# The first routing with the scores of either half of the tokens side by side, and the router's logits made with tokens stationary

### Which function is being tuned?

```python
# h2: [1024, 1024] tokens, E = 16 experts, each of capacity 128
probs = softmax(h2 @ w_router, axis=experts)
gates, idx = top_k(probs.T, 128)               # for each expert: its best tokens
xs = h2[idx]                                   # gathered rows
ye = (silu(xs @ w_gate) * (xs @ w_up)) @ w_down
out = zeros.at[idx].add(ye * gates[..., None])
```

### Which lines change?

The probabilities are laid out with 32 partitions for each half of the tokens (16 used, 16 filled with zeros), 512 tokens along the row, so that a round works on 64 partitions of 512 elements. The sixteen rounds stay, since all 128 best could lie in one half. That leaves two descending lists for each expert. The list of the first half, and that of the second half in reverse order (a matmul by a reversed identity), stand side by side; the larger value of each pair is one of the best 128, and its row number is chosen by the same comparison. The list that results isn't sorted, which the experts don't need. The logits are made with 128 tokens stationary and the router's 16 columns moving, and so come out with tokens on partitions at once; the eviction by ScalarE and the eight transposes behind it fall away. The table of constants grows by 128 columns.

```diff
@@ -2489,18 +2489,26 @@
 def route1(nc, bank, cst, hT, w_router, acc, idx, gates, ahead, w_gate, w_up):
 
 
+
+    S = 32
+    HALF = T // 2
+    assert CAP <= HALF
     with Stage(nc, "route1") as st:
         wr = st.sb("wr", [P, KD, E1])
-        lT = st.sb("lT", [E1, T])
-        lg, ex = st.sb("lg", [P, NT, E1]), st.sb("ex", [P, NT, E1])
+        lg, ex = st.sb("lg", [P, NT, E1]), st.sb("ex", [P, NT, S])
         mx, sm = st.sb("mx", [P, NT]), st.sb("sm", [P, 2, NT])
-        af = [st.sb("af0", [E1, T]), st.sb("af1", [E1, T])]
-        va, ix, ixf = st.sb("va", [E1, CAP]), st.sb("ix", [E1, CAP], U32), st.sb("ixf", [E1, CAP])
+        af = [st.sb("af0", [2 * S, HALF]), st.sb("af1", [2 * S, HALF])]
+        vi, ix = st.sb("vi", [2 * S, 2, CAP]), st.sb("ix", [2 * S, CAP], U32)
+        lists = st.sb("lists", [P, 2, 2 * S])
+        pair = st.sb("pair", [P, 2, 2, E1])
+        first, gap = st.sb("first", [P, E1]), st.sb("gap", [P, E1])
+        best = st.sb("best", [P, E1])
         zero = st.sb("zero", [P, D])
-        w_in, l_mm, l_ev, tr, chain, e_ready, af_mm, af_ev, ixf_ready, fin_mm, fin = (
-            st.sem(n) for n in ("w_in", "l_mm", "l_ev", "tr", "chain", "e_ready", "af_mm", "af_ev", "ixf_ready", "fin_mm", "fin"))
-        zeroed, cleared, p_ready, d_ready = st.sem("zeroed"), st.sem("cleared"), st.sem("p_ready"), st.sem("d_ready")
-        ident = cst[:, CONST["ident"]:CONST["ident"] + P]
+        w_in, l_mm, chain, e_ready, af_mm, af_ev, ixf_ready, fin_mm, fin = (
+            st.sem(n) for n in ("w_in", "l_mm", "chain", "e_ready", "af_mm", "af_ev", "ixf_ready", "fin_mm", "fin"))
+        zeroed, cleared, p_ready, d_ready, padded = (st.sem(n) for n in ("zeroed", "cleared", "p_ready", "d_ready", "padded"))
+        listed, pair_mm = st.sem("listed"), st.sem("pair_mm")
+        ident, reverse = (cst[:, CONST[n]:CONST[n] + P] for n in ("ident", "rev"))
         with nc.Block() as block:
             @block.sync
             def _(sp):
@@ -2515,62 +2523,73 @@
             @block.gpsimd
             def _(pool):
                 nc.gpsimd.memset(zero[:, :], 0.0).then_inc(zeroed, 1)
+                nc.gpsimd.memset(ex[:, :, E1:S], 0.0).then_inc(padded, 1)
 
             @block.tensor
             def _(pe):
                 pe.wait_ge(w_in, 16)
-                for c in range(2):
+                for i in range(NT):
                     for k in range(KD):
-                        last = nc.tensor.matmul(bank[c][0:E1, :], wr[:, k, :], hT[:, k, c * BANK:(c + 1) * BANK],
+                        last = nc.tensor.matmul(bank[2][:, i * E1:(i + 1) * E1], hT[:, k, i * P:(i + 1) * P], wr[:, k, :],
                                                 start=(k == 0), stop=(k == KD - 1))
-                    last.then_inc(l_mm, 1)
-                pe.wait_ge(l_ev, 2)
+                last.then_inc(l_mm, 1)
+                pe.wait_ge(p_ready, 1)
+                pe.wait_ge(padded, 1)
                 for i in range(NT):
-                    last = nc.tensor.transpose(bank[2][:, i * E1:(i + 1) * E1], lT[:, i * P:(i + 1) * P], ident[0:E1, 0:E1])
-                last.then_inc(tr, 1)
-                pe.wait_ge(p_ready, 1)
-                for i in range(NT):
-                    last = nc.tensor.transpose(bank[3 + i // 4][0:E1, (i % 4) * P:(i % 4 + 1) * P], ex[:, i, :], ident)
+                    h = i // 4
+                    last = nc.tensor.transpose(bank[3 + h][0:S, (i % 4) * P:(i % 4 + 1) * P], ex[:, i, :], ident)
                 last.then_inc(af_mm, 1)
                 pe.wait_ge(ixf_ready, 1)
-                nc.tensor.transpose(bank[5][:, 0:E1], va[:, :], ident[0:E1, 0:E1])
-                nc.tensor.transpose(bank[5][:, E1:2 * E1], ixf[:, :], ident[0:E1, 0:E1]).then_inc(fin_mm, 1)
+                for n in range(2):
+                    last = nc.tensor.transpose(bank[5][:, n * 2 * S:(n + 1) * 2 * S], vi[:, n, :], ident[0:2 * S, 0:2 * S])
+                last.then_inc(fin_mm, 1)
+                pe.wait_ge(listed, 1)
+                for h, order in enumerate((ident, reverse)):
+                    last = nc.tensor.matmul(bank[6][:, h * 2 * E1:(h + 1) * 2 * E1], order, lists[:, :, h * S:h * S + E1],
+                                            start=True, stop=True)
+                last.then_inc(pair_mm, 1)
 
             @block.scalar
             def _(act):
-                for c in range(2):
-                    act.wait_ge(l_mm, c + 1)
-                    nc.scalar.activation(lT[:, c * BANK:(c + 1) * BANK], bank[c][0:E1, :], ACT.Copy).then_inc(l_ev, 1)
                 act.wait_ge(d_ready, 1)
-                nc.scalar.activation(ex[:, :, :], lg[:, :, :], ACT.Exp).then_inc(e_ready, 1)
+                nc.scalar.activation(ex[:, :, 0:E1], lg[:, :, :], ACT.Exp).then_inc(e_ready, 1)
 
             @block.vector
             def _(dve):
                 link = Steps(chain)
-                dve.wait_ge(tr, 1)
+                dve.wait_ge(l_mm, 1)
                 lp = bank[2][:, 0:NT * E1].rearrange("p (n e) -> p n e", e=E1)
                 dve.wait_ge(chain, link(nc.vector.tensor_reduce(mx[:, :], lp, AX_X, ALU.max)))
                 nc.vector.tensor_tensor(lg[:, :, :], lp, mx[:, :].unsqueeze(2).to_broadcast([P, NT, E1]), ALU.subtract)\
                     .then_inc(d_ready, 1)
                 dve.wait_ge(e_ready, 1)
-                dve.wait_ge(chain, link(nc.vector.tensor_reduce(sm[:, 0, :], ex[:, :, :], AX_X, ALU.add)))
+                dve.wait_ge(chain, link(nc.vector.tensor_reduce(sm[:, 0, :], ex[:, :, 0:E1], AX_X, ALU.add)))
                 dve.wait_ge(chain, link(nc.vector.reciprocal(sm[:, 1, :], sm[:, 0, :])))
-                nc.vector.tensor_tensor(ex[:, :, :], ex[:, :, :], sm[:, 1, :].unsqueeze(2).to_broadcast([P, NT, E1]),
+                nc.vector.tensor_tensor(ex[:, :, 0:E1], ex[:, :, 0:E1], sm[:, 1, :].unsqueeze(2).to_broadcast([P, NT, E1]),
                                         ALU.mult).then_inc(p_ready, 1)
                 dve.wait_ge(af_mm, 1)
-                for c in range(2):
-                    dve.wait_ge(chain, link(nc.vector.tensor_copy(af[0][:, c * BANK:(c + 1) * BANK], bank[3 + c][0:E1, :])))
-
-                for r in range(CAP // 8):
-                    v8, i8, a, b = va[:, 8 * r:8 * r + 8], ix[:, 8 * r:8 * r + 8], af[r % 2], af[(r + 1) % 2]
+                for h in range(2):
+                    dve.wait_ge(chain, link(nc.vector.tensor_copy(af[0][h * S:(h + 1) * S, :], bank[3 + h][0:S, :])))
+
+                for n in range(CAP // 8):
+                    v8, i8, a, b = vi[:, 0, 8 * n:8 * n + 8], ix[:, 8 * n:8 * n + 8], af[n % 2], af[(n + 1) % 2]
                     dve.wait_ge(chain, link(nc.vector.max(v8, a[:, :])))
                     link(nc.vector.max_index(i8, v8, a[:, :]))
                     dve.wait_ge(chain, link(nc.vector.match_replace(b[:, :], v8, a[:, :], -1.0)))
-                nc.vector.tensor_copy(ixf[:, :], ix[:, :]).then_inc(ixf_ready, 1)
+                nc.vector.tensor_copy(vi[:, 1, :], ix[:, :]).then_inc(ixf_ready, 1)
                 dve.wait_ge(fin_mm, 1)
-                nc.vector.tensor_copy(gates[:, :], bank[5][:, 0:E1]).then_inc(fin, 1)
-                nc.vector.tensor_copy(idx[:, 0:E1], bank[5][:, E1:2 * E1]).then_inc(fin, 1)
-                nc.vector.tensor_copy(idx[:, E1:E1 + 1], bank[5][:, E1:E1 + 1]).then_inc(fin, 1)
+                nc.vector.tensor_copy(lists[:, :, :].rearrange("p n e -> p (n e)"), bank[5][:, 0:4 * S]).then_inc(listed, 1)
+                dve.wait_ge(pair_mm, 1)
+                dve.wait_ge(chain, link(nc.vector.tensor_copy(pair[:, :, :, :].rearrange("p h n e -> p (h n e)"), bank[6][:, 0:4 * E1])))
+                nc.vector.tensor_tensor(gates[:, :], pair[:, 0, 0, :], pair[:, 1, 0, :], ALU.max).then_inc(fin, 1)
+                link(nc.vector.tensor_tensor(first[:, :], pair[:, 0, 0, :], pair[:, 1, 0, :], ALU.is_ge))
+                dve.wait_ge(chain, link(nc.vector.scalar_tensor_tensor(gap[:, :], pair[:, 0, 1, :], -float(HALF), pair[:, 1, 1, :],
+                                                                       ALU.add, ALU.subtract)))
+                dve.wait_ge(chain, link(nc.vector.tensor_tensor(gap[:, :], gap[:, :], first[:, :], ALU.mult)))
+                dve.wait_ge(chain, link(nc.vector.scalar_tensor_tensor(best[:, :], pair[:, 1, 1, :], float(HALF), gap[:, :],
+                                                                       ALU.add, ALU.add)))
+                nc.vector.tensor_copy(idx[:, 0:E1], best[:, :]).then_inc(fin, 1)
+                nc.vector.tensor_copy(idx[:, E1:E1 + 1], best[:, 0:1]).then_inc(fin, 1)
 
 
 def experts1(nc, bank, cst, h2, w_gate, w_up, w_down, acc, idx, gates, xs_in, added, ahead, room):
@@ -4690,6 +4709,7 @@
     put("pair", (i[:, None] // 64 == i[None] // 64) * 1.0)
     put("pairx", (i[:, None] // 64 != i[None] // 64) * 1.0)
     put("ones", np.ones((P, P)))
+    put("rev", np.eye(P)[::-1])
     put("lower", (i[:, None] < i[None]) * 1.0)
```

(2 more changed lines are left out.)

### What did one profiled run look like?

How to read it: one execution, slowest core, us unless ns; L and a number is a source line. 1 busy time by engine, 2 the same in 40 slices (tenths; PEclk the granted TensorE clock), 3 DMA queues, 4 the chain that set the end, 5 groups by cost and what they waited for, 6 DMA issues and landing times. The chain is left out here.

```text
span 4676.1 us, 74178 instructions
## 1 busy us (share of the span) xinstructions
PE 3935.4 (84%) x30377; PEld 3129.9 (67%) x30377; DVE 2750.4 (59%) x4013; ACT 2038.5 (44%) x3432; POOL 469.5 (10%) x376
## 2 busy tenths in 40 slices
PE   6999877878897739999859898699989887599994
PEld 4888554458885617888748666577777654488883
DVE  4331354766665668999741575455443364599995
ACT  3111123635553307777531444355532232377772
POOL 0000012210003100111010232000000000111111
PEclk8999877989998869999969999899999898799997
DMA  5442212742223439999642333222133205699996
GB/s 203 140 158 83 101 59 70 216 133 73 80 75 140 135 132 361 397 389 397 252 166 86 102 111 94 91 82 71 45 124 117 91 23 204 263 410 412 409 413 250
DMA packets 374024, 836.79 MB, mean 179 GB/s; under 512 B 32383, under 2 KB 244895, under 8 KB 323254
## 3 DMA queue, kind: packets, MB, share of 16 engines
q1 hardware_dynamic: 355598, 781.99, 45.8%
q0 software_dynamic: 12032, 41.96, 2.8%
q10 hardware_dynamic: 6056, 8.08, 0.5%
HBM read 671.98 MB, written 159.96 MB: 178 GB/s over the span
## 5 line engine op out<-in xcount | busy, mean ns | idle before, releaser
L4476 DVE TENSOR_TENSOR moe_lo<-moe_raw,moe_hi 128x2048 fp32r<-128x2048 f32 x192 | 428.3, 2286 | 33.8 <-ACT moe_hi L4431 33.8
L515 PE MATMUL psum<-proj_hi,proj_w 128*128 128x512 f32 (+2 forms) x1440 | 410.0, 370 | 12.9 <-DVE proj_w L557 11.3
L4431 ACT ACTIVATE moe_hi<-moe_raw 128x2048 fp32r<-128x2048 f32 x192 | 356.9, 1910 | 41.1 <-PE psum L4392 41.1
L515 PEld LDWEIGHTS psum<-proj_hi,proj_w 128*128 128x128 f32 (+1 forms) x1440 | 259.4, 188 | 66.1 <-DVE proj_w L557 11.7
L515 PE MATMUL psum<-proj_lo,proj_w 128*128 128x512 f32 (+2 forms) x720 | 265.6, 369 | 0.0
L2771 DVE TENSOR_TENSOR moe_lo<-ahead_raw,moe_hi 128x2048 fp32r<-128x2048 f32 x96 | 219.0, 2289 | 22.5 <-ACT moe_hi L2719 22.4
L2771 DVE TENSOR_TENSOR moe_lo<-lT,moe_hi 128x2048 fp32r<-128x2048 f32 x96 | 218.9, 2289 | 21.7 <-ACT moe_hi L2719 21.7
L2719 ACT ACTIVATE moe_hi<-ahead_raw 128x2048 fp32r<-128x2048 f32 x96 | 184.1, 1919 | 69.9 <-PE psum L2672 69.9
L2719 ACT ACTIVATE moe_hi<-lT 128x2048 fp32r<-128x2048 f32 x96 | 183.8, 1918 | 66.1 <-PE psum L2672 66.1
L526 DVE COPY proj_out<-psum 128x512 f32<-128x512 f32 (+2 forms) x45 | 28.7, 638 | 310.0 <-PE psum L515 310.0
L1829 DVE COPY_PREDICATED chunks_X<-chunks_msk,psum 128x128 f32<-128x128 int32 x400 | 107.6, 302 | 143.5 <-PE psum L1579 126.4
(11 more groups left out here) (647 smaller groups left out, 9863.4 us busy)
## 6 DMA issues: line engine op xcount, KB each, us to landing
moe_raw<-in_w_gate_up SPq DMA_DIRECT2D x128, 1024.0 KB, 9.6
moe_raw<-in_w_down SPq DMA_DIRECT2D x64, 1024.0 KB, 7.7
lT<-in_w_gate SPq DMA_DIRECT2D x36, 1024.0 KB, 9.0
ahead_raw<-in_w_down SPq DMA_DIRECT2D x36, 1024.0 KB, 7.7
ahead_raw<-in_w_up SPq DMA_DIRECT2D x32, 1024.0 KB, 10.2
lT<-in_w_up SPq DMA_DIRECT2D x32, 1024.0 KB, 9.1
ahead_raw<-in_w_gate SPq DMA_DIRECT2D x28, 1024.0 KB, 9.0
lT<-in_w_down SPq DMA_DIRECT2D x28, 1024.0 KB, 8.0
```

Of the source, the lines that this page charges most:

```text
L515: ins = nc.tensor.matmul(bank[e * nch + c][0:width, 0:n], l, r, start=(k == 0 and i == 0), stop=(k == KD - 1 and i == 2))
L4431: nc.scalar.activation(hi[:, n % R], raw[:, n % RAW], ACT.Copy).then_inc(s["hi_ready"], 1)
L4476: nc.vector.tensor_tensor(lo[:, n % R], raw[:, n % RAW], hi[:, n % R], ALU.subtract).then_inc(s["lo_ready"], 1)
```

### What were the times without the change?

| What | us |
|---|---|
| time, median of 3 runs (4679.23 to 4681.09) | 4680.63 |
| time of the profiled execution | 4678.47 |
| its span in the profile | 4676.1 |
| TensorE busy in the span | 3935.4 |
| VectorE busy in the span | 2750.4 |
| ScalarE busy in the span | 2038.5 |
| stretch 1685 to 1705: VectorE busy of 20.00 / TensorE busy | 18.27 / 1.32 |
| stretch 1705 to 1725: VectorE busy of 20.00 / TensorE busy | 19.66 / 0.00 |
| stretch 1725 to 1744: VectorE busy of 19.00 / TensorE busy | 18.66 / 0.00 |

### Did it help?

Change in run time: -0.28%.

| What | Before | After |
|---|---|---|
| median of 14 runs each, us | 4681.06 | 4670.16 |
| lowest and highest, us | 4678.69 to 4688.73 | 4661.35 to 4675.96 |
| ratio, with 95% interval | 1 | 0.9972 (0.9964 to 0.9981) |

The change makes the kernel faster by 0.28%, about 13 us by the ratio (9 to 17 us by its interval; the two medians are 10.9 us apart). The forecast was 28 us.

What follows compares the result with a forecast made beforehand. Routing was taken to stand alone on the path, its gain reaching the end whole: 25.6 us from the rounds plus 5 from the logits minus 2.7 for the merge, 28 us, so 4652.6 us, range 4646.5 to 4658.5.

Steps and rivals of the forecast that it cites:

- The search: Sixteen rounds on VectorE: each of 48 passes at half length loses about 0.53 us, 25.6 us off the path.
- The merge: Joining the two lists at the end of routing, on the path: copies, matmuls and small VectorE operations cost 2.7 us.
- What follows passes on the gain: Expert stage behind the routing, paced by its own splitting of weights: whatever routing gives back reaches the end whole.
- The zeroing stores: Stores beside the routing rounds: taken to be done before the rounds end, so not to become the limit; no size.
- The logits: Router logits on TensorE: 64 weight blocks at 0.2 us take 12.8 us, a gain of about 5 us, between 2 and 9.
- The strongest way to the other side: Search passes paid by elements over all partitions: the 58 us would double, about 4736 us; chance of slower 0.01.

### Why the prediction went wrong

**What the measured time comes from.** The kernel got 13.4 us faster between the first logit matmul and the first gather: the search gave 25.5 us, the merge took 2.5 us, and the new logits took 9.6 us. With the logits put back to the old form and the rest of the change kept, the kernel ran at 0.9944 of the time before (0.9929 to 0.9958); with the new logits alone it ran at 1.0021 (1.0011 to 1.0031). The main cause of the shortfall is thus the router's logits with tokens stationary: they became 128 records of 0.215 us, a weight load and a matmul each, 27.5 us in all, where the old form took 16.6 us.

**The search: right.** The prediction had each of the 48 passes lose 0.53 us with half the length, 25.6 us in all, at no price for four times the partitions. The passes fell from 1216, 1206 and 1197 ns to 686, 677 and 668 ns, with 64 partitions in place of 16: 25.5 us less in all. (The rounded 0.53 us would make 25.4 us.)

**The merge: right.** The copies, matmuls and small operations that join the two lists were forecast at 2.7 us. From the start of the last round to the first gather the changed kernel took 0.9 us more, with a round that is 1.6 us shorter, which makes 2.5 us.

**What follows passes on the gain: right, but not for the reason given.** The zeroing stores were done before the rounds ended: from 1705 us on no transfer is seen in the changed kernel until the gathers. The expert stage, from the first gather to the start of the last scatter, took 577.8 us before (1750.9 to 2328.7 us) and 578.1 us after (1744.9 to 2323.0 us). And a stretch that was shorter by 22.6 us, with the old logits, gave a kernel faster by 26 us (20 to 33). The prediction held that the experts are paced by the splitting of their weights. The table by windows of the kernel before doesn't bear that out:

```profile
core 0: us, PE busy (x) PEld busy (x) DVE busy (x) ACT busy (x) POOL busy (x), PEclk, DMA share, GB/s
1780.00:2300.00 520.00, 520.00 (x2402) 434.53 (x2401) 479.80 (x301) 387.56 (x271) 59.52 (x28) 1.00 1.00 387
```

TensorE shows no gap and the transfers a share of 1.00, while VectorE and ScalarE, which do the splitting, have idle time. What sets the pace there no run separates.

**The logits: wrong, and this is the step that failed.** The prediction said that the 64 weight blocks of the new logits, at 0.2 us each, take 12.8 us, a gain of about 5 us "between 2 and 9"; it was a loss of 9.6 us. Two things were in that sum:

- The count. The diff has 64 matmul calls, but the trace has 128 records, two weight loads and two matmuls for each fp32 call. The page of before already said so: its logits are 16 calls in the code and 32 records in the profile, and the prediction spoke of them as "32 matmuls". Its yardstick for the price, the transposes of the experts' gathered tokens, has one record a call (8 calls, 8 records). So a price per record was multiplied by a count of calls. With half of the logit sum left out, 64 records took 13.8 us, and the stretch from the logits to the first gather came to 59.3 us, 27.0 us under before, close to the 28 us of the forecast. The 64 records that were not counted make 12.8 us at 0.2 us, out of the 14.7 us between 12.8 and 27.5 us.
- The price. 0.2 us was taken between two prices of those transposes, 0.25 us for the first eight and 0.14 us for 48 later ones. It was 0.215 us, within these bounds, because the granted clock stayed at 0.50 for all 27 us; the old logits, with 512 columns a matmul, had seen it rise to 1.00 after 5.4 us. With the clock brought up by wide matmuls ahead of the logits, a record took 0.10 us, but only for the first six microseconds. By that price, as an estimate, 128 records at 1.00 would take 12.8 us, so the forecast time of the logits would have come out with either half the records or twice the clock.

The Trainium skill, "TensorE: Matmul & The Clock Gate", section "LDWEIGHTS (loading the stationary operand)", gives the time of a weight load as the number of its columns divided by 1.2, in ns, which makes an estimate of 107 ns for 128 columns. In the traces a load and its matmul together came every 0.10 us where the clock read 1.00, close to that, and every 0.215 us where it read 0.50, twice as much. "FP8 and Floating Point Precision" of the Trainium skill, section "TensorE Precision Notes", says that a true fp32 product takes four passes through the array. How many passes a record holds no run here shows; the trace has two records for each call, 128 for 64.

**The strongest way to the other side** was a search that is paid by elements over all partitions, 4736 us. It didn't come: the passes over 64 x 512 elements took 0.68 us, those over 16 x 1024, half as many elements, 1.21 us.

### What carries over to other kernels?

Before a measured price is multiplied by a number of calls, see how many records one call makes in the profile (a record is one instruction as the profile lists it): here an fp32 matmul made two and a transpose one, and the ratio stood in the trace of before (16 calls, x32). Turning a thin matmul round, so that the large operand is stationary, traded few wide matmuls for many weight loads here: 64 full blocks for 16 columns each cost 27.5 us against 16.6 us, 10.9 us more, where the eviction and transposes that they saved had cost 1.3 us. The search alone, with the old logits kept, would have been the better change, at 0.9944 of the time before. The search for the best of a long row, on the other hand, was paid by the length along a partition, so idle partitions were a place to put the other half of the row, even at twice the lists and a merge of 2.5 us.

### What did the hardware show that was not expected?

During the new logits, matmuls of 16 columns behind full weight loads, TensorE was busy by the profile for 27 us without a gap, and its granted clock stayed at 0.50; brought to 1.00 by matmuls of 512 columns, it fell back after some six microseconds of such records. Why it did so no run here separates.

The time ahead of the routing scatters more than the whole effect. The program there is the same in all six kernels but for a constants table 128 columns larger in some, yet TensorE came to the logits at 1664.6 us in the kernel before, 1672.0 us in the changed one, and, with the table as large, at 1661.0 us and 1657.8 us in two of the experiments (the old logits put back, and half of the logit sum left out, the latter on another chip). Most of the 7.4 us between the first two arose in the retention stage, an earlier part of the block, where the granted clock averaged 0.76 before and 0.69 after from 566 to 710 us. So one pair of spans, 3.2 us apart, would have told a wrong story; the stretch from the first logit matmul to the first gather, and 14 runs of each kernel, agree on 13 us.
